# Norms that keep their scaled output in SBUF, and one more iteration of seven products in the convolved stages

**Profiler page.** The page is one execution under the profiler, slowest core; times in us unless marked ns, Lnnn a source line. Parts: engine busy times, 40 slices in busy tenths (PEclk is TensorE's granted clock), DMA queues, the critical chain, the costliest instruction groups (busy, mean ns, idle before and its releaser), DMA issues.

```text
span 2385.0 us, 36878 instructions
## 1 busy us (share of the span) xinstructions
PE 2340.6 (98%) x14899; PEld 2037.7 (85%) x14899; DVE 1587.9 (67%) x2174; ACT 1029.4 (43%) x1352; POOL 339.0 (14%) x294
## 2 busy tenths in 40 slices
PE   7699999999999999999999999999999999999999
PEld 7688899988886678999878779999888877899987
DVE  8845877846536777777585546899534545799942
ACT  6421544532225725445234444556423344455622
POOL 6402000002002240000224241000121002000000
PEclk9899999999999999999999999999999999999999
DMA  2422333233232122332333313233332212333332
GB/s 58 104 97 90 105 107 105 83 101 113 89 99 69 40 94 85 107 103 82 96 107 110 89 64 114 82 105 89 101 102 85 93 66 71 89 107 107 85 107 85
DMA packets 328844, 219.67 MB, mean 92 GB/s; under 512 B 11188, under 2 KB 319050, under 8 KB 328618
## 3 DMA queue, kind: packets, MB, share of 16 engines
q1 hardware_dynamic: 322298, 208.46, 29.6%
q0 software_dynamic: 3024, 7.90, 1.4%
q10 hardware_dynamic: 3360, 1.02, 0.2%
HBM read 206.59 MB, written 2.10 MB: 87 GB/s over the span
## 4 chain that ended last, share of the span: by engine, by line
PE 90%; DVE 4%; POOL 3%; ACT 2%; issue 1%; SPq 0%; DMA 0%; DVEq 0%; ACTq 0%; POOLq 0%
PE psum L1380 9%; PE psum L1382 9%; PE psum L1381 9%; PE psum L1136 9%; PE psum L1138 9%; PE psum L1137 9%; PE psum L1349 3%; PE psum L1350 3%; PE psum L1351 3%; PE psum L1524 2%; PE psum L1525 2%; PE psum L1526 2%; PE psum L1248 1%; PE psum L1244 1%; PE psum L1245 1%; PE psum L1228 1%
## 5 line engine op out<-in xcount | busy, mean ns | idle before, releaser
L2093 ACT CAST w_hi<-w_stage 128x2048 fp32r<-128x2048 f32 x129 | 246.7, 1912 | 691.8 <-PE psum L1138 408.4
L2973 DVE TENSOR_TENSOR w_lo<-w_stage,w_hi 128x2048 fp32r<-128x2048 f32 x126 | 300.0, 2381 | 275.6 <-ACT w_hi L2093 275.6
L1380 PE MATMUL psum<-x_sum_hi,w_hi 128*128 128x256 f32 x1088 | 308.0, 283 | 0.2 <-issue 0.2
L1382 PE MATMUL psum<-x_sum_hi,w_lo 128*128 128x256 f32 x1088 | 307.9, 283 | 0.0
L1381 PE MATMUL psum<-x_sum_lo,w_hi 128*128 128x256 f32 x1088 | 307.9, 283 | 0.0
L2163 ACT CAST w_hi<-w_parts 128x1024 fp32r<-128x1024 f32 x204 | 213.3, 1049 | 200.9 <-PE psum L1382 111.1
L3101 DVE TENSOR_TENSOR w_lo<-w_parts,w_hi 128x1024 fp32r<-128x1024 f32 x204 | 248.1, 1219 | 51.7 <-ACT w_hi L2163 50.5
L1380 PE MATMUL psum<-x_hi,w_hi 128*128 128x256 f32 x816 | 230.9, 283 | 0.0
L1381 PE MATMUL psum<-x_lo,w_hi 128*128 128x256 f32 x816 | 230.9, 283 | 0.0
L1382 PE MATMUL psum<-x_hi,w_lo 128*128 128x256 f32 x816 | 230.9, 283 | 0.0
L1136 PE MATMUL psum<-hidden_raw_hi,w_hi 128*128 128x512 f32 x572 | 223.6, 391 | 0.3 <-DVE w_lo L2973 0.3
(11 more groups left out here) (584 smaller groups left out, 5283.5 us busy)
## 6 DMA issues: line engine op xcount, KB each, us to landing
w_stage<-in_ffn_w_down_dram SPq DMA_DIRECT2D x64, 704.0 KB, 4.6
w_parts<-in_ffn_w_gu_dram SPq DMA_DIRECT2D x144, 256.0 KB, 3.4
w_parts<-in_ffn_w_gate_dram SPq DMA_DIRECT2D x64, 256.0 KB, 3.1
w_parts<-in_ffn_w_up_dram SPq DMA_DIRECT2D x64, 256.0 KB, 3.1
w_stage<-in_sb_w_qkv_dram SPq DMA_DIRECT2D x12, 1024.0 KB, 5.1
w_stage<-in_od_w_in_dram SPq DMA_DIRECT2D x12, 1024.0 KB, 5.2
w_stage<-in_ev_w_in_dram SPq DMA_DIRECT2D x10, 1024.0 KB, 5.0
w_stage<-in_ssm_w_glu_dram SPq DMA_DIRECT2D x8, 1024.0 KB, 5.5
```

What stands on the lines that cost most here:

```text
L1380: nc.tensor.matmul(dst, hi, x_hi[:, k, :], start=(start and k == 0), stop=False, skip_group_check=True)
L1382: mm = nc.tensor.matmul(dst, lo, x_hi[:, k, :], start=False, stop=(k == DC // 2 - 1), skip_group_check=True)
L2093: nc.scalar.copy(whi[:, half, :], wst[:, half, :]).then_inc(whi_done, 1)
L2973: V.tensor_tensor(wlo[:, half, :], wst[:, half, :], whi[:, half, :].bitcast(F32), ALU.subtract).then_inc(wlo_done, 1)
```

**Timings so far.**

| what | value |
|---|---|
| time, median of 3 runs | 2387.68 us (2387.07 to 2388.07) |
| the profiled execution, its own time | 2386.84 us |
| its span | 2385.0 us |
| TensorE (PE) busy | 2340.6 us, 98% |
| weight loads of TensorE (PEld) busy | 2037.7 us, 85% |
| VectorE (DVE) busy | 1587.9 us, 67% |
| ScalarE (ACT) busy | 1029.4 us, 43% |
| GpSimd (POOL) busy | 339.0 us, 14% |
| granted TensorE clock, mean | 0.996 |
| chain of work that ended last, TensorE's share | 90% |

**Reference program.**

```python
def rms_norm(x, g):
    xf = x.astype(jnp.float32)
    return xf * lax.rsqrt(jnp.mean(xf * xf, -1, keepdims=True) + EPS) * g.astype(jnp.float32)

def conv_ffn(h, w_gate, w_up, conv_w, conv_b, w_down):
    g = causal_dwconv(h @ w_gate, conv_w, conv_b)
    return (jax.nn.silu(g) * (h @ w_up)) @ w_down

...
        h = rms_norm(x, norm_ffn_g[layer]).astype(x.dtype)
        x = x + conv_ffn(h, ffn_w_gate[layer], ffn_w_up[layer], ffn_conv_w[layer],
                         ffn_conv_b[layer], ffn_w_down[layer]).astype(x.dtype)
```

**Patch.** The norms 5 and 7 (ahead of conv0 and conv1) write their scaled output into eight chunks of `hidden_raw` that the stage fills only later, instead of two PSUM banks used in turn, and no longer wait for a bank to come free. The sums of activation parts are taken from there, in five steps, where the kernel before added high and low parts in twelve. Three of the steps stand inside the first plain iteration, two behind it, and the second plain iteration is the last: nine iterations of seven products follow instead of eight. The order in which two PSUM banks alternate is counted from the end.

```diff
-SEVEN = {"gu0": 2, "gu1": 2, "conv0": 3, "conv1": 3}
+SEVEN = {"gu0": 2, "gu1": 2, "conv0": 2, "conv1": 2}
 SEVEN_ITERS = {name: FC // 2 - plain for name, plain in SEVEN.items()}
-X_STEPS = {"gu0": 4, "gu1": 4, "conv0": 12, "conv1": 12}
+X_STEPS = {"gu0": 4, "gu1": 4, "conv0": 5, "conv1": 5}
...
+        def normed(n, m):
+            if n == 6:
+                return scaled[m % 2][:, 0:HALF]
+            return hraw[:, FC - DC + m % DC, TOKEN_HALVES[m // DC]]
...
-        def x_bank(tile, i):
-            return bank[4 + 2 * tile + i % 2]
+        def x_bank(name, tile, i):
+            return bank[4 + 2 * tile + (SEVEN_ITERS[name] - 1 - i + (name in ("conv0", "conv1"))) % 2]
...
-                    for n, made in ((2, 3), (3, 7), (0, 10)):
+                    for n, made in ((2, 1), (3, 3), (0, 4)):
                         round_sum(n, made)
-                    plain_gates(plain - 1, lambda: round_sum(1, 12))
+                    plain_gates(plain - 1, lambda: round_sum(1, 5))
...
-                    nc.scalar.copy(xhi[:, m % DC, TOKEN_HALVES[m // DC]], scaled[m % 2][:, 0:HALF]).then_inc(ln_hi, 1)
+                    nc.scalar.copy(xhi[:, m % DC, TOKEN_HALVES[m // DC]], normed(n, m)).then_inc(ln_hi, 1)
...
-                def x_sums_from_parts_early():
+                def normed_sums_early():
                     dve.wait_ge(x_ready, x_count(norm_in + 1))
-                    b11, b21 = high_low(first, 0), high_low(second, 0)
-                    difference(1, x_sum[2][:, :, :], high_low(second, 1), high_low(first, 1))
-                    step(4, V.tensor_tensor(x_sum[3][:, :, :], x_sum[2][:, :, :], b11[0], ALU.add))
-                    step(5, V.tensor_tensor(x_sum[3][:, :, :], x_sum[3][:, :, :], b11[1], ALU.add))
-                    step(6, V.tensor_tensor(x_sum[3][:, :, :], x_sum[3][:, :, :], b21[0], ALU.subtract))
-                    step(7, V.tensor_tensor(x_sum[3][:, :, :], x_sum[3][:, :, :], b21[1], ALU.subtract))
-
-                def x_sums_from_parts_late():
+                    step(1, V.tensor_tensor(x_sum[2][:, :, :], normed_part(1, 1), normed_part(0, 1), ALU.subtract))
+                    step(2, V.tensor_tensor(x_sum[3][:, :, :], x_sum[2][:, :, :], normed_part(0, 0), ALU.add))
+                    step(3, V.tensor_tensor(x_sum[3][:, :, :], x_sum[3][:, :, :], normed_part(1, 0), ALU.subtract))
+
+                def normed_sums_late():
                     dve.wait_ge(wlo_done, (st.it0 + plain) * 2)
-                    b11 = high_low(first, 0)
-                    difference(8, x_sum[0][:, :, :], b11, high_low(first, 1))
-                    step(11, V.scalar_tensor_tensor(x_sum[1][:, :, :], x_sum[2][:, :, :], -1.0, b11[0], ALU.mult, ALU.subtract))
-                    step(12, V.tensor_tensor(x_sum[1][:, :, :], x_sum[1][:, :, :], b11[1], ALU.subtract))
+                    step(4, V.tensor_tensor(x_sum[0][:, :, :], normed_part(0, 0), normed_part(0, 1), ALU.subtract))
+                    step(5, V.scalar_tensor_tensor(x_sum[1][:, :, :], x_sum[2][:, :, :], -1.0, normed_part(0, 0), ALU.mult, ALU.subtract))
...
                     if conv:
                         for u in range(2):
                             taps(i * 2 + u, u, bank[u])
+                        normed_sums_early()
                     for u in range(2):
                         plain_hidden(i, u)
                     split(st.it0 + i + 1, 1)
...
                     plain_iteration(0)
-                    x_sums_from_parts_early()
-                    plain_iteration(1)
-                    x_sums_from_parts_late()
+                    normed_sums_late()
                     x_sum_low(0, 3)
...
-                    if m >= 2:
+                    if m >= 2 and n == 6:
 
                         dve.wait_ge(x_ready, x_count(n) + m - 1)
-                    V.scalar_tensor_tensor(scaled[m % 2][:, 0:HALF], res[:, c, TOKEN_HALVES[h]], prm[:, gcol + c:gcol + c + 1],
+                    V.scalar_tensor_tensor(normed(n, m), res[:, c, TOKEN_HALVES[h]], prm[:, gcol + c:gcol + c + 1],
                                            rstd_half[h], ALU.mult, ALU.mult).then_inc(rms_t, 1)
```

More of the change, by code:

```diff
@@ L1391, in seven_products @@
                 for i in range(SEVEN_ITERS[name]):
-                    x_of = [x_bank(tile, i)[:, 0:HALF] for tile in range(2)]
+                    x_of = [x_bank(name, tile, i)[:, 0:HALF] for tile in range(2)]
                     for tile in range(2):
@@ L2184, in fork @@
                         act.wait_ge(evac_done, hidden_count(name, i - 1, 1))
-                    nc.scalar.copy(y_half(tile), x_bank(tile, i)[:, 0:HALF]).then_inc(copied, 1)
+                    nc.scalar.copy(y_half(tile), x_bank(name, tile, i)[:, 0:HALF]).then_inc(copied, 1)
                 def gate_first(i):
@@ L2204, in gate_second @@
                     if conv:
-                        nc.scalar.activation(tmp_a[:, 1, :], x_bank(0, i), ACT.Copy, scale=tap(layer, TAPS - 1, m)).then_inc(conv_a, 1)
+                        nc.scalar.activation(tmp_a[:, 1, :], x_bank(name, 0, i), ACT.Copy, scale=tap(layer, TAPS - 1, m)).then_inc(conv_a, 1)
                     else:
-                        nc.scalar.activation(tmp_a[:, 1, :], x_bank(0, i), ACT.Silu, scale=-1.0).then_inc(act_out, 1)
+                        nc.scalar.activation(tmp_a[:, 1, :], x_bank(name, 0, i), ACT.Silu, scale=-1.0).then_inc(act_out, 1)
                 def silu_first(i):
@@ L3045, in x_sums @@
                     step(4, V.scalar_tensor_tensor(x_sum[3][:, :, :], x_sum[1][:, :, :], -1.0, b21, ALU.mult, ALU.subtract))
[L3047 to L3054, removed]
@@ L3065, in x_sums_from_parts_late, with normed_part @@
-                def x_sums_from_parts_late():
+                def normed_part(rows, tokens):
+                    k = FC - DC + rows * (DC // 2)
+                    return hraw[:, k:k + DC // 2, TOKEN_HALVES[tokens]]
+                def normed_sums_early():
+                    dve.wait_ge(x_ready, x_count(norm_in + 1))
+                    step(1, V.tensor_tensor(x_sum[2][:, :, :], normed_part(1, 1), normed_part(0, 1), ALU.subtract))
+                    step(2, V.tensor_tensor(x_sum[3][:, :, :], x_sum[2][:, :, :], normed_part(0, 0), ALU.add))
+                    step(3, V.tensor_tensor(x_sum[3][:, :, :], x_sum[3][:, :, :], normed_part(1, 0), ALU.subtract))
@@ L3113, in seed @@
                     dve.wait_ge(copied, copied_count(name, i, 2 * tile + 1))
-                    V.tensor_tensor(w_half(tile), x_bank(tile, i)[:, 0:HALF], z_kept[:, tile, :], ALU.add).then_inc(added, 1)
+                    V.tensor_tensor(w_half(tile), x_bank(name, tile, i)[:, 0:HALF], z_kept[:, tile, :], ALU.add).then_inc(added, 1)
                 def join(i, tile):
-                    x = x_bank(tile, i)
+                    x = x_bank(name, tile, i)
                     dve.wait_ge(product_done, products_count(name, i, 9 + 2 * tile))
@@ L3124, in taps_second @@
                 def taps_second(i):
-                    taps(2 * (plain + i) + 1, 1, x_bank(0, i))
+                    taps(2 * (plain + i) + 1, 1, x_bank(name, 0, i))
                 def hidden_first(i):
@@ L3135, in hidden_second @@
                     dve.wait_ge(act_out, gated_count(name, i, 2))
-                    V.scalar_tensor_tensor(hraw[:, 2 * (plain + i) + 1, :], x_bank(1, i), -1.0, tmp_a[:, 1, :],
+                    V.scalar_tensor_tensor(hraw[:, 2 * (plain + i) + 1, :], x_bank(name, 1, i), -1.0, tmp_a[:, 1, :],
                                            ALU.mult, ALU.mult).then_inc(evac_done, 1)
@@ L3180, in conv_start @@
                     plain_iteration(0)
-                    x_sums_from_parts_early()
-                    plain_iteration(1)
-                    x_sums_from_parts_late()
+                    normed_sums_late()
                     x_sum_low(0, 3)
                     for u in range(2):
-                        taps(4 + u, u, bank[u])
+                        taps(2 + u, u, bank[u])
                     x_sum_low(1, 4)
@@ L3190, in conv_start @@
                     low_pair(0, 0, 0)
-                    plain_hidden(2, 0)
+                    plain_hidden(1, 0)
                     low_pair(0, 0, 1)
@@ L3194, in conv_start @@
                         sum_of_three(0, tile)
-                    plain_hidden(2, 1)
+                    plain_hidden(1, 1)
                     low_pair(0, 1, 0)
@@ L3657, in low @@
                     dve.wait_ge(ln_hi, 4 * LN_UNITS + done + m + 1)
-                    V.tensor_tensor(xlo[:, c, tokens], scaled[m % 2][:, 0:HALF], xhi[:, c, tokens].bitcast(F32),
+                    V.tensor_tensor(xlo[:, c, tokens], normed(n, m), xhi[:, c, tokens].bitcast(F32),
                                     ALU.subtract).then_inc(x_ready, 1)
```

**Estimate beforehand.** The prediction took TensorE to bound both convolved stages. Gains of 3.2 us (iterations) and 1.4 us (norm) less 0.6 us (late cast) made 4.0 us, from 2387.7 to 2383.7 us, range 2381.2 to 2386.6.

**Outcome.** New time over old: 1.0035, so close to no change.

The kernel after takes 2396.19 us (median, 2394.97 to 2396.92), the kernel before in the same comparison 2387.81 us (2387.07 to 2388.14). The ratio is 1.0035, 95% interval 1.0025 to 1.0044: the change makes it slower, by 8.4 us.

What follows compares the result with a forecast made beforehand.

Steps and rivals of the forecast that it cites:

- slower by over 0.2%: Whole kernel: the case of a time longer by more than 0.2%, given a chance of 0.06.
- the norm's term: Norm ahead of each convolved stage: scaling into SBUF drops the wait for the buffer, 0.7 us gained each, 1.4 us together.
- the other terms: Both convolved stages: 3.2 us gained by swapping iterations, 0.6 us lost by the later cast of the next weights.
- The exchange of iterations: Each convolved stage: a plain iteration (21.75 us) becomes one of seven products (20.16 us), 1.59 us gained each, 3.2 us together.
- The end of the stage: Weight ring at each stage's end: next weights' cast starts about 2.9 us later, costing 0.3 us each, 0.6 us together.
- The sums one iteration earlier: Before the seven products: three steps of about 1.25 us fit VectorE's 4.00 us idle time, no new TensorE wait.
- The strongest way to a longer time: Both stages: late cast delays hidden chunks, stops TensorE its whole 2.9 us, norm gives nothing: 2390.3 us; slower had 0.06.

**Why the prediction was wrong.**

The prediction was 2383.7 us, in a range of 2381.2 to 2386.6 us. The time is 2396.19 us, 8.4 us above the kernel before. The main cause is one VectorE instruction ahead of each convolved stage. When the norm's output moved from PSUM to SBUF, the subtraction that makes an activation's low part had both inputs in SBUF, and once ahead of each stage it met a GpSimd subtraction of 2048 columns that also reads SBUF. The VectorE instruction then took 4.60 us instead of 0.42 us, until GpSimd was done; TensorE stood still for 4.31 us and then ran at half the clock (granted 0.50 instead of 1.00) for some 5 us; in the second stage it was 4.32 us and then 3.5 us. With GpSimd's subtraction cut to 16 columns (the rest of that low part left out) and nothing else changed, the kernel after took 2383.9 us; with the norm's move alone put into the kernel before, it took 2397.45 us. The kernel before took 2387.35 us beside them.

To "slower by over 0.2%", which is what came, the forecast gave a chance of 0.06.

*The step that failed* is the norm's term: "Scaling into SBUF drops the wait for the buffer, so I count 0.7 us in each stage". It counted the wait that the move removes and put at nothing what the move adds to the operations that read the moved data. Instead of -0.7 us, the first plain iteration of each stage grew by 5.64 and 4.90 us. The 0.7 us itself was a good estimate: without the meeting with GpSimd the iteration took 24.74 us against 25.48 before, 0.74 us less. That kernel was 3.45 us faster than the kernel before, where the forecast was 4.0 us, so the other terms together hold to within 0.6 us.

The Trainium skill has the rule in "SBUF — State Buffer", section "Who interferes with whom": a VectorE instruction with two SBUF inputs contends with a GpSimd instruction that reads SBUF, and whichever comes second is blocked until the first has finished. The trace agrees with that rule: the VectorE instruction began 0.19 us after GpSimd's and ended 0.28 us after it, and with one input in PSUM it ran in 0.42 us beside GpSimd.

*The exchange of iterations* was priced right: 21.75 us for a plain iteration and 20.16 us for one of seven products, 1.59 us in each stage. In the trace the plain iterations shrink by 21.76 us, and those of seven products grow by 20.16 us, ahead of the loss at the stage's end.

*The end of the stage*: it was foreseen that with nine iterations the first half of the ring of weight slots comes free two products later and the cast of the next weights is late. The forecast was 2.9 us later; counted back from the stage's last matmul it began 2.26 us later (2.50 us ahead of it instead of 4.76). The term for what this costs was too small: 0.3 us for each stage, and the next stage started 0.52 us later. With the norm back in PSUM and the rest of the change kept (the sums then read the high parts alone), the kernel took 2385.03 us, 2.3 us less than before, and twice (1.59 - 0.52) is 2.1 us, within the interval.

*The sums one iteration earlier* were said to fit without a new wait, and they did: three steps of 1.22 to 1.23 us filled VectorE's idle time, and TensorE waited for none.

*The strongest way to a longer time* was sought at the wrong place: a late cast that stops TensorE at the end of both stages (2390.3 us). That place cost 1.0 us in all.

**What to carry to other kernels.**

Moving an operand from PSUM to SBUF changes more than its own access: list every VectorE instruction that now has two inputs in SBUF, and look at what GpSimd runs at that time. The instruction that was held up here shows no longer wait (1.13 us before it, held up or not) but a longer busy time, so compare the length of one instruction with its equals. A long stop of TensorE can cost more than its own length: here stops of 4.48 and 4.47 us brought 2.34 and 1.60 us more at half the clock.

**What the runs showed of the hardware that was not expected.**

VectorE's held-up instruction is listed as 4.60 us of busy time, begun 0.19 us after the GpSimd instruction of 4.51 us, in both stages of the kernel after, and with the same two lengths in the kernel that had the norm's move alone. It seems to go the other way round too. The timeline of the kernel after, GpSimd and VectorE, ahead of the norm, with the same VectorE operation later on its own in the last line of the first block; the second block is the same pair in the kernel before:

```profile
1434.77 1.04 POOL L813 TENSOR_TENSOR tmp_a<-residual 128x512 f32<-128x512 f32 x1 [7.80 <-DVE residual L3303]
1435.89 1.30 POOL L815 TENSOR_TENSOR tmp_a<-tmp_a 128x512 f32<-128x512 f32 x1
1437.27 2.97 POOL L813 TENSOR_TENSOR tmp_a<-residual 128x512 f32<-128x512 f32 x1
...
1436.62 2.72 DVE L2978 TENSOR_TENSOR w_lo<-w_stage,w_hi 128x2048 fp32r<-128x2048 f32 x1 [1.31 <-ACT w_hi L2098]
...
1469.01 2.29 DVE L2978 TENSOR_TENSOR w_lo<-w_stage,w_hi 128x2048 fp32r<-128x2048 f32 x1 [5.41 <-ACT w_hi L2098]
```

```profile
1436.04 2.97 POOL L808 TENSOR_TENSOR tmp_a<-residual 128x512 f32<-128x512 f32 x1
...
1435.40 2.71 DVE L2973 TENSOR_TENSOR w_lo<-w_stage,w_hi 128x2048 fp32r<-128x2048 f32 x1 [1.31 <-ACT w_hi L2093]
```

GpSimd's squaring of a chunk, 1.04 us long, takes 2.97 us beside a VectorE subtraction with two SBUF inputs that began before it, and that subtraction, which began during GpSimd's addition of 1.30 us, takes 2.72 us where it takes 2.29 us alone. No run took this pair apart, so its cause is read from the coincidence only. It stands in the kernel before too (2.97 and 2.71 us), off the path: GpSimd's sum was ready at 1440.38 us, and TensorE, busy with other matmuls until then, took it at 1440.76 us. The interference could have been read there.
